# Prompt attention two units at a time in a decoder trunk step

## What was changed

In each pass TensorE now does the scores of two units, then both masks, both transposes, both products with the values. The first key transposes of a pass are grouped by three, and the end of unit u+3 is no longer carried into the next pass. ScalarE and VectorE have their lists put in matching order. `early_high` and `early_low` split the first weights of the output projection.

```diff
+            def scores_pair(u):
+                for v in (u, u + 1):
+                    r, t, br = unit(v)
+                    pe.wait_ge(q["qs_ready"], r + 1)
+                    if v >= 2:
+                        pe.wait_ge(q["o_added"], v - 1)
+                    for g in range(G):
...
+                        nc.tensor.matmul(ps[:, 2 * (v % 2) + g, 0:(t + 1) * 128], qs[r % 2][gp, t * 128:(t + 1) * 128],
+                                         zr[gp, KV0 + 2 + 2 * br, 0:(t + 1) * 128], start=True, stop=True)
+                for v in (u, u + 1):
+                    r, t, br = unit(v)
+                    for g in range(G):
+                        last = nc.tensor.matmul(ps[:, 2 * (v % 2) + g, t * 128:(t + 1) * 128], identb[:], causal[:],
+                                                start=False, stop=True, skip_group_check=True)
+                    last.then_inc(q["scores"], 1)
...
TensorE
             for n in range(NB):
                 u = 4 * n
-                keys_t(n, 2)
-                scores_p(u)
-                if n:
-                    turned_p(u - 1)
                 keys_t(n, 3)
-                keys_t(n, 4)
-                if n:
-                    values_p(u - 1)
-                keys_t(n, 5)
-                keys_t(n, 6)
-
-                scores_p(u + 1)
-                keys_t(n, 7)
-                keys_t(n, 8)
+                scores_pair(u)
+                for m in range(4, 9):
+                    keys_t(n, m)
+                scores_s(n)
+
                 turned_p(u)
-                scores_s(n)
+                turned_p(u + 1)
                 values_p(u)
-
-                turned_p(u + 1)
-                scores_p(u + 2)
+                values_p(u + 1)
+
                 turned_s(n)
-                values_p(u + 1)
-
+                scores_pair(u + 2)
                 values_s(n)
-                scores_p(u + 3)
+
                 turned_p(u + 2)
+                turned_p(u + 3)
                 if n + 1 < NB:
-                    keys_t(n + 1, 0)
-                    keys_t(n + 1, 1)
+                    for m in range(3):
+                        keys_t(n + 1, m)
                 values_p(u + 2)
-            turned_p(UNITS - 1)
-            values_p(UNITS - 1)
+                values_p(u + 3)
ScalarE
-                if n:
-                    copied_p(u - 1)
                 keys_s(n, 3)
                 probs_p(u)
                 keys_s(n, 5)
-
+                probs_p(u + 1)
                 keys_s(n, 7)
                 keys_s(n, 8)
-                probs_p(u + 1)
+
                 copied_p(u)
-
+                copied_p(u + 1)
                 probs_s(n)
-                copied_p(u + 1)
                 probs_t_s(n)
                 probs_p(u + 2)
-
+                probs_p(u + 3)
+
+                if n == NB - 1:
+                    early_high(0)
                 copied_p(u + 2)
+                copied_p(u + 3)
                 if n + 1 < NB:
                     keys_s(n + 1, 1)
-                probs_p(u + 3)
-            early_high(0)
             early_high(1)
-            copied_p(UNITS - 1)
VectorE
             keys_s(0, 0)
+            keys_s(0, 2)
             for n in range(NB):
                 u = 4 * n
-                keys_s(n, 2)
-                if n:
-                    scaled_p(u - 1)
                 negmax_p(u)
                 keys_s(n, 4)
-                if n:
-                    add_p(u - 1)
+                negmax_p(u + 1)
                 keys_s(n, 6)
-
                 scaled_p(u)
-                negmax_p(u + 1)
                 scaled_p(u + 1)
+
+                negmax_s(n)
+                add_p(u)
+                add_p(u + 1)
                 if n % 2 and n + 1 < NB:
                     prompt_queries((n + 1) // 2)
-
-                negmax_s(n)
-                add_p(u)
+                probs_t_s(n)
                 negmax_p(u + 2)
-                probs_t_s(n)
-                add_p(u + 1)
+                negmax_p(u + 3)
+                out_s(n)
+
                 scaled_p(u + 2)
-
-                out_s(n)
-                negmax_p(u + 3)
+                scaled_p(u + 3)
                 if n + 1 < NB:
                     keys_s(n + 1, 0)
+                    keys_s(n + 1, 2)
+                else:
+                    early_low(0)
                 add_p(u + 2)
-            scaled_p(UNITS - 1)
-            early_low(0)
+                add_p(u + 3)
             early_low(1)
-            add_p(UNITS - 1)
```

More of the change, by code:

```diff
@@ L1324, in _ @@
             last.then_inc(q["op_in_psum"], 1)
[L1327 to L1339, removed]
+            def scores_pair(u):
[5 more added lines that the diff above has]
+                    for g in range(G):
+                        gp = slice(g * HD, (g + 1) * HD)
+                        nc.tensor.matmul(ps[:, 2 * (v % 2) + g, 0:(t + 1) * 128], qs[r % 2][gp, t * 128:(t + 1) * 128],
[6 more added lines that the diff above has]
+                    last.then_inc(q["scores"], 1)
             def turned_p(u):
@@ L1417, in values_s @@
                 last.then_inc(q[f"s_pv{b}"], 1)
-            keys_t(0, 0)
-            keys_t(0, 1)
+            for m in range(3):
+                keys_t(0, m)
             for n in range(NB):
                 u = 4 * n
-                keys_t(n, 2)
-                scores_p(u)
-                if n:
-                    turned_p(u - 1)
                 keys_t(n, 3)
-                keys_t(n, 4)
-                if n:
-                    values_p(u - 1)
-                keys_t(n, 5)
-                keys_t(n, 6)
-                scores_p(u + 1)
-                keys_t(n, 7)
-                keys_t(n, 8)
+                scores_pair(u)
+                for m in range(4, 9):
+                    keys_t(n, m)
+                scores_s(n)
                 turned_p(u)
-                scores_s(n)
+                turned_p(u + 1)
                 values_p(u)
-                turned_p(u + 1)
-                scores_p(u + 2)
+                values_p(u + 1)
                 turned_s(n)
-                values_p(u + 1)
+                scores_pair(u + 2)
                 values_s(n)
-                scores_p(u + 3)
                 turned_p(u + 2)
+                turned_p(u + 3)
                 if n + 1 < NB:
-                    keys_t(n + 1, 0)
-                    keys_t(n + 1, 1)
+                    for m in range(3):
+                        keys_t(n + 1, m)
                 values_p(u + 2)
-            turned_p(UNITS - 1)
-            values_p(UNITS - 1)
+                values_p(u + 3)
             def early_out(t, halves, chunks, first, last):
```

## The computation

```
def win_attn(q, k, v, q_pos, k_pos):
    s = jnp.einsum('nqgrd,nkgd->ngrqk', qg, k) * SCALE
    d = q_pos[:, None] - k_pos[None, :]
    p = masked_softmax(s, (d >= 0) & (d < WINDOW) & (k_pos[None, :] >= 0))
    o = jnp.einsum('ngrqk,nkgd->nqgrd', p.astype(v.dtype), v)

o = (gates[:, :, 0, :, None] * o_cmp + gates[:, :, 1, :, None] * o_sel
     + gates[:, :, 2, :, None] * o_win)
return jnp.concatenate([o.reshape(n, t, D_ATTN), y_conv], axis=-1) @ w_out
```

## The kernel as it stood

| | us |
|---|---|
| median of 3 runs | 1346.31 (1342.36 to 1349.29) |
| profiled execution | 1339.19 |
| its span | 1337.5 |
| PE busy in the span | 1254.5 (94%) |
| DVE busy | 837.6 (63%) |
| ACT busy | 490.5 (37%) |
| PE busy in the 175 us from 687 to 862 | 162.38 |
| DVE, ACT busy there | 113.14, 98.91 |

### Its profile

How to read it: one execution, slowest core, us unless ns; L and a number is a source line. 1 busy time by engine, 2 the same in 40 slices (tenths; PEclk the granted TensorE clock), 3 DMA queues, 4 the chain that set the end, 5 groups by cost and what they waited for, 6 DMA issues and landing times.

```text
span 1337.5 us, 29525 instructions
## 1 busy us (share of the span) xinstructions
PE 1254.5 (94%) x11653; PEld 1144.2 (86%) x11653; DVE 837.6 (63%) x1310; ACT 490.5 (37%) x931; POOL 442.7 (33%) x360
## 2 busy tenths in 40 slices
PE   6999999999999989999979999896799999999995
PEld 5999999999999979989956666695699999999994
DVE  4787378557737885324546666656866666666657
ACT  4322123222312233232235555414654444444434
POOL 0352034104403512000054354002565555555531
PEclk9999999999999989999989999897799999999998
DMA  4787166335716522323186685025133333333201
GB/s 143 208 225 198 50 195 200 97 99 176 216 58 195 163 80 60 67 59 91 38 283 217 212 266 190 18 79 184 46 128 111 111 109 112 111 111 111 95 33 68
DMA packets 193334, 174.25 MB, mean 130 GB/s; under 512 B 22595, under 2 KB 183538, under 8 KB 192820
## 3 DMA queue, kind: packets, MB, share of 16 engines
q1 hardware_dynamic: 187060, 155.64, 38.6%
q0 software_dynamic: 6144, 16.79, 3.7%
HBM read 168.44 MB, written 8.10 MB: 132 GB/s over the span
## 4 chain that ended last, share of the span: by engine, by line
PE 78%; DVE 10%; issue 3%; DMA 3%; ACT 3%; SPq 1%; POOL 0%; POOLq 0%; DVEq 0%; ACTq 0%
PE ps L869 27%; PE ps L1049 17%; PE ps L998 8%; PE ps L925 8%; PE ps L895 4%; PE ps L1376 2%; DVE dlo L1932 2%; DMA draw<-in_ffa_down_dram 2%; PE ps L1412 1%; DVE glo L1927 1%; PE ps L1392 1%; PE ps L1347 1%; PE ps L1461 1%; PE ps L1334 1%; PE ps L1237 1%
## 5 line engine op out<-in xcount | busy, mean ns | idle before, releaser
L869 PE MATMUL ps<-xh,ghi 128*128 128x272 f32 x1136 | 237.7, 290 | 3.9 <-DVE glo L1927 3.2
L779 POOL COPY perm<-landing 128x1024 f32<-128x1024 f32 x64 | 139.3, 2197 | 301.6 <-DMA landing<-in_cache_cmp_kv_dram 301.6
L869 PE MATMUL ps<-xl,ghi 128*128 128x272 f32 x1136 | 235.1, 288 | 0.0
L869 PE MATMUL ps<-xh,glo 128*128 128x272 f32 x1136 | 234.8, 288 | 0.0
L2002 DVE SCALAR_TENSOR_TENSOR x<-ps,x 128x544 f32<-128x544 f32 x176 | 126.8, 720 | 98.9 <-PE ps L925 98.3
L869 PEld LDWEIGHTS ps<-xh,ghi 128*128 128x128 f32 x1136 | 178.3, 189 | 6.1 <-DVE glo L1927 3.9
L869 PEld LDWEIGHTS ps<-xl,ghi 128*128 128x128 f32 x1136 | 178.7, 189 | 0.0
L869 PEld LDWEIGHTS ps<-xh,glo 128*128 128x128 f32 x1136 | 178.5, 189 | 0.0
L1927 DVE TENSOR_TENSOR glo<-graw,ghi 128x1024 fp32r<-128x1024 f32 x73 | 92.0, 1261 | 103.8 <-ACT ghi L1513 101.6
L456 POOL DMA_DIRECT2D page<-in_cache_sel_kv_dram x128 | 69.9, 547 | 222.0 <-issue 217.8
L1519 ACT ACTIVATE dhi<-draw 128x128 fp32r<-128x128 f32 x176 | 53.4, 307 | 225.5 <-PE ps L925 205.6
(11 more groups left out here) (403 smaller groups left out, 2678.8 us busy)
## 6 DMA issues: line engine op xcount, KB each, us to landing
landing<-in_cache_cmp_kv_dram SPq DMA_DIRECT2D x256, 128.0 KB, 2.5
page<-in_cache_sel_kv_dram SPq DMA_DIRECT2D x128, 128.0 KB, 5.0
page<-in_cache_sel_kv_dram POOLq DMA_DIRECT2D x128, 128.0 KB, 5.3
graw<-in_ffa_gate_dram SPq DMA_DIRECT2D x22, 512.0 KB, 4.5
graw<-in_ffa_up_dram SPq DMA_DIRECT2D x22, 512.0 KB, 4.0
draw<-in_ffa_down_dram SPq DMA_DIRECT2D x88, 128.0 KB, 2.8
graw<-in_w_in_dram SPq DMA_DIRECT2D x44, 256.0 KB, 3.3
raw_gate<-in_ffb_gate_dram SPq DMA_DIRECT2D x11, 1024.0 KB, 5.3
```

Source lines behind the costliest of these rows:

```text
L779: pool.tensor_copy(perm[:, :, :, at:at + QUAD].rearrange("p x d a -> p a x d"), landing[j % 2][:].rearrange("p a (x d) -> p a x d", d=HD)) ...
L869: last = nc.tensor.matmul(out[:, h, 0:HALF], a[:, k, :], b[:, k, h * HALF:(h + 1) * HALF], start=(k == 0 and a is hi and b is xhi), stop=( ...
```

## Measured

The edit cost 3.0% of the run time.

| | before | after |
|---|---|---|
| median, us | 1347.8 (4 runs, 1342.36 to 1349.52) | 1383.38 (4 runs, 1378.85 to 1387.58) |
| span of the profiled execution | 1337.5 | 1385.9 |
| start of the first key transpose | 687.7 | 695.3 |
| from there to the transpose that follows the loop | 169.9 | 207.9 |
| from there to the end | 479.9 | 482.7 |

The ratio of after to before is 1.0301, with a 95% interval of 1.0266 to 1.0336. The kernel is slower by 35.6 us in the medians. The profiled pair differs by 48.4 us, more than the medians: the execution profiled before is faster (1339.19 us) than the four above, the one after is the slowest of its four (1387.58). Of the 48.4, 38.0 lie in the loop, 7.6 ahead of it, where the two programs are the same, and 2.8 behind it.

What follows compares the result with a forecast made beforehand. The prediction took TensorE to bound the loop, busy 19.06 of 20 us. Waits of 3.4 + 2.1 + 0.4 less 1.2 make 4.7 us a pass, 37 over 8; less 3 at the end, 34 more: 1380 us, range 1362 to 1396.

Steps and rivals of the forecast that it cites:

- 4.7 us more a pass: Whole pass: new waits of 3.4, 2.1 and 0.4 us, less 1.2 of old waits; times 8 is 37 us.
- 3.4 us of idle time: First half, before the sample's scores: a 7.9 us chain against about 4.5 us of TensorE work leaves about 3.4 idle.
- 2.1 for the transposes behind the output copy: Second half: VectorE copies the sample's output before dividing u+2 and u+3, so TensorE waits some 2.1 us to transpose.
- The 0.4 for the sample's exponents: Second half: the sample's exponents, now behind two copies, cost 0.4 us more a pass.
- The old waits: TensorE's waits left in a pass before the change, about 1.2 us, which the new waits absorb.
- TensorE's work as unchanged: Whole loop: the change adds and removes no work, only moves what stands between a result and its use.
- both other engines for a third idle: In the loop: VectorE and ScalarE are each a third idle while TensorE is busy 19.06 of 20 us.
- 3 us gained: End of the loop: about 3 us gained, as the last unit is no longer finished behind both weight splits.
- The forecast of +34 us: Whole kernel: 37 us more over 8 passes, about 3 gained at the end, so 34 more; slower at 0.92.
- The rival: TensorE's queue runs ahead, copies come early enough, old waits and tail close: about 1335 us; faster by over 0.5%: 0.03.

## Review

### Why the prediction came out right, and where it did not

**The main cause.** TensorE is the engine that bounds the loop, and pairing the two wide units of a pass put their long chain (maximum 1.23 us, exponents twice 0.69, then copies and the second unit's exponents) behind the scores of both, with only five groups of key transposes to fill it. TensorE waits 2.65 us there in each of 8 passes. With that pair undone, and the engines' lists of that half in the order that fits single units, everything else of the change kept, the pass fell from 24.27 to 22.07 us and the kernel took 1358.48 us against 1383.38. The kernel before takes 1347.8 us, 20.56 a pass. The second half of a pass adds 1.2 us: VectorE copies the sample's output ahead of the narrow units' divisions, and with that copy behind them a pass took 23.20 us. The clock, which fell behind some of the new waits, adds about 9 us over the loop.

**The pass.** Forecast: 4.7 us more a pass. Measured: 3.7 at full clock. By runs, each undoing more of the change than the one before, it splits into 2.2 for the wide pair and its lists, 0.3 for finishing the fourth unit in its own pass and for the key transposes grouped by three (22.07 against 21.8 with the whole first half as before), and 1.2 for the second half (21.8 against 20.56). The split holds in that order only: in the kernel before, with all units single, finishing the fourth unit in its own pass alone made a pass 4.75 us longer, for TensorE then waits 2.20 us for that unit's division, and the clock falls. With the narrow units paired, as in the kernel after, TensorE waits 0.41 us for it.

The terms one by one. In the first half the forecast was 3.4 us of idle time; it is 2.65, since the chain up to the sample's scores takes 7.38 us and not 7.9, and TensorE has 4.73 us of work in it and not 4.5. In the second half it was 2.1 for the transposes behind the output copy, and it is 1.26 + 0.41 = 1.67; moving that copy behind the divisions took 1.07 us off a pass. The 0.4 for the sample's exponents, now behind two copies, did not come: TensorE's wait for them fell from 0.59 to 0.40. A wait of 0.46 that the forecast lacks came in its place, for ScalarE's copies of the two wide units ahead of the products with the values. The old waits were put at 1.2 and are 0.9. And the forecast took TensorE's work as unchanged, where its busy time fell by 0.5 us a pass with the masks of a pair together. The prediction also took both other engines for a third idle; ScalarE is idle 8.84 of 20 us, which changes no term.

**The cause named for the first half.** The prediction gave two: ScalarE's exponents of the second unit ahead of the last key copies, and the work that TensorE has lost there, which is that of the unit before and the first wide unit's transposes. Putting the two copies first, with nothing else changed, brought 0.75 us a pass; the missing work of the unit before costs 0.3. Both are small. What the forecast had as a term of its sum, but did not name as a cause, is that the chain starts late: VectorE's first maximum now waits for the second unit's scores too. Giving each unit its mask right behind its scores started the chain 0.65 us sooner. How the rest of the 2.2 us divides between the later start and the first wide unit's transposes, which in the run without the pair stood ahead of the sample's scores again, was not measured apart; with both put right 0.5 us of waits stay in the first half.

The lists are why an order can cost this much. The Trainium skill, "PSUM — Partial Sum Buffer", section "Engine vs sequencer instructions", says that ScalarE, VectorE and GpSimd take their queues strictly in order, and that TensorE's matmuls start and complete in program order. The trace agrees: key group 7 lay transposed in PSUM from 777.8 us on, and ScalarE copied it only at 779.46, behind the exponents of the second wide unit.

**The end.** Forecast: 3 us gained, since the last unit is no longer finished behind both weight splits. The mechanism is there. In the kernel before TensorE waits 1.68 and 0.93 us for that unit's division and copy; in the kernel after, 0.41 and 0.32:

```profile
853.92 0.66 PE L1347 MATMUL ps<-ident,zr 128*128 128x128 f32 x4 [1.68 <-DVE zr L2508]
855.50 1.12 PE L1357 MATMUL ps<-ppt,kvtok 128*64 128x128 f32 x8 [0.93 <-ACT ppt L1824]
```

From the last pass's first scores to the transpose behind the loop took 25.55 us before, 5.0 more than a pass; with the key copies first it takes 24.37, 0.85 more than a pass of that kernel. So about 4 us are gained there, although one wait grew from 0.6 to 1.9 us, for VectorE's minima, which stand behind the second half of the weight splits. In the profile of the kernel after only 1.3 of it is left (27.98 us, 3.7 more than a pass), as the clock fell in that pass; and the first pass, which in the kernel before had no carried unit (19.25 us), gives those 1.3 back.

**The clock, which the prediction left out.** The loop grew by 37.6 us from the first wide scores on (168.4 to 206.0), and eight times 3.7 is 29.7. In four stretches of the kernel after the granted clock drops, each time behind a wait of 1.45 us or more. These windows hold three of them, in the seventh, the eighth and the first pass:

```profile
868.00:875.20 7.20, 5.91 (x32) 5.12 (x32) 3.15 (x5) 1.28 (x3) 4.99 (x5) 0.53 0.45 113
882.60:889.50 6.90, 6.88 (x39) 3.08 (x40) 1.52 (x3) 0.23 (x1) 0.00 (x0) 0.56 0.00 0
...
704.00:708.50 4.50, 3.86 (x23) 1.06 (x27) 0.71 (x2) 0.58 (x2) 0.00 (x0) 0.62 0.15 46
```

The third pass has the fourth: the sample's 16 wide score matmuls take 3.41 us there and 1.92 in the pass after it. With full clock nearly throughout (0.99), as in the run with the key copies first, PE's busy time in the loop was 155.11 us; in the kernel after it was 162.12. That is 7.0 us, and as the clock fell in that run's seventh pass too, the sum over passes comes to more: at full clock PE is busy 19.11 us in a pass, and in the first, third and seventh it was 20.57, 20.80 and 21.78; in the last it was 20.56 against 17.72 with the key copies first. So the fallen clock cost about 8.7 us on top of the waits. The Trainium skill, "TensorE: Matmul & The Clock Gate", section "What's actually happening", has it that "the default state is throttled, and activity releases the throttle". The trace agrees in that the clock falls only behind waits in this loop; but not behind each, for five of the eight waits of 1.45 us left it at 1.00, and which of them are hit was not settled.

**The sum.** The forecast of +34 us met a measured +35.6 because errors cancel, which is luck in the number. In the profiled pair the loop's 37.6 us are made of 29.7 for eight passes (forecast 37), 1.3 for the first pass (not forecast), about 8.7 of clock and 2.2 of longer waits in the seventh pass, told below (neither forecast), less about 4 at the end (forecast 3). So 7 us too many for the passes and 1 too few for the end stood in for 12 us of clock, seventh and first pass. What is left over, 3.6 us, is the difference between this pair's loop and the 34; in the medians it is 1.6.

The rival, that the copies come early enough and the old waits close, needed ScalarE to have room; its list ran without a gap from 776.53 to 780.56, with TensorE waiting on it.

### What to carry to other kernels

Where one engine bounds a loop and units go through a chain over three engines, taking stages two by two starts the chain later and spends the filler earlier: before pairing, add up the chain from the pair's last matmul to the first use, and the bounding engine's work that is left between. An order is worth what its neighbours leave: finishing a unit early cost 4.75 us a pass between single units and 0.3 where the narrow units were paired. Put in each helper's list first what the bounding engine waits for next, and what only frees a buffer last. And count an idle wait of TensorE of a microsecond or two at more than its length, as here it took the clock down for some microseconds behind it in part of the passes.

### What the runs showed of the hardware that was not expected

One pass of the kernel after, the seventh, takes 29.19 us (846.06 to 875.25) and not 24.27. GpSimd's casts for the output projection are freed by that sample's last value product, and the divisions of the two narrow units, u+2 and u+3, now stand just behind the same product. The timeline of the kernel after, VectorE and GpSimd:

```profile
865.04 0.64 POOL L805 CAST xh<-yconv 128x544 fp32r<-128x544 f32 x1 [10.17 <-PE ps L1418]
...
865.54 1.63 DVE L2499 TENSOR_SCALAR zr<-zr,small,gate_p 128x128 f32<-128x128 f32 x2
865.76 1.33 POOL L807 TENSOR_TENSOR xl<-yconv,xh 128x544 fp32r<-128x544 f32 x1
...
867.28 1.96 DVE L2499 TENSOR_SCALAR zr<-zr,small,gate_p 128x256 f32<-128x256 f32 x2
```

The same divisions take 0.60 and 0.73 us in other passes; TensorE's waits grow from 1.26 and 0.41 us to 2.29 and 1.63, and then the clock falls. In the kernel before the division of u+2 was done first (VectorE at 827.86, GpSimd from 829.26) and that pass took 20.56 us:

```profile
827.86 0.60 DVE L2508 TENSOR_SCALAR zr<-zr,small,gate_p 128x128 f32<-128x128 f32 x2
...
829.26 0.64 POOL L805 CAST xh<-yconv 128x544 fp32r<-128x544 f32 x1 [6.49 <-PE ps L1415]
```

The slow divisions stand beside GpSimd's casts and subtractions in all five kernels in which the output copy comes ahead of both: 1.63 us, and 1.95 or 1.96. With that copy put behind them the division of u+2 starts at 864.66, ahead of GpSimd's first cast at 865.44, and takes 0.60 us; that of u+3 starts at 865.58 and takes 2.06. And in the kernel before the division of u+3 meets the casts, in the pass after (832.91, 1.21 us where it is 0.73 elsewhere). So in these kernels the divisions beside GpSimd's work are slow whatever the order, and those ahead of it are not. The Trainium skill, "GPSIMD Engine Reference", section "1. Specifications", says that GpSimd shares its SBUF interfaces with VectorE, with contention for some VectorE instructions. The traces agree in that the divisions are slow only beside that work; no run moved the casts or showed the interface, so that it is what they share is only argued.
